# Gate and up of two feed-forward layers: 17 of 22 units as seven half-size products of combined operands, all additions on VectorE

## What was changed

The two SwiGLU layers get a routine of their own on each engine, `ffn_fast`; the third feed-forward layer keeps `ffn`.

Units 0 to 4 stay as they were, but read an input copy in the last 8 chunks of the hidden buffer (`xu_h`, `xu_l`), which also means that the fill ahead of the layer no longer waits for `x_released`. Beside them VectorE and ScalarE build operands for the rest (`operands`): the input scaled by gain and `rstd`, cut in two halves of features (chunks 0 to 3, 4 to 7) and two halves of tokens, and four sums of such quarters per chunk pair, all as high and low parts (`xh`, `xl`, `t_h`, `t_l`).

Each unit from 5 to 21 is then seven products ("pieces") of 4 blocks over 256 tokens, with the sums of Winograd's form of Strassen's method: the four quarters of the unit's weights (512 columns each in `raw`) enter as they are or as one of four sums that VectorE makes (`wsum`, and two in place in `raw`). Each piece's 512 columns of weights are split on their own: `hi` on ScalarE, `lo` on VectorE, into one of 8 slots. Piece (n, 0) is made between pieces (n-1, 4) and (n-1, 5). Results of 256 columns go in turn to the banks 0 to 5. ScalarE copies that of piece 0 to `fork`; the other sums are VectorE's: `gate_left`, `second_sum`, `third_sum`, `right_sums`, `gate_right`, `up_left`. Silu is made in two halves. No multiplication by `rstd` is left in these units.

VectorE and ScalarE make operands 4 pieces ahead of the step they are in (`LEAD`); the first four of a group are made ahead of it.

The order of a layer is now: units 0 to 4; units 5 to 11; the down product over hidden chunks 0 to 11, added to `hT` (6 units of weights); units 12 to 21; the down product over chunks 12 to 21 (5 units). The stream on the host is put in that order; its size is the same.

```diff
+PLAIN, CUT = 5, 12
+GROUPS = ((PLAIN, CUT, "SSSSSSS", (20, 21, 40)), (CUT, FC, "SSSSSSSSSS", (20, 21)))
+def pieces_of(first, last):
+    order = [(first, 0)]
+    for n in range(first, last):
+        early = [(n + 1, 0)] if CUTS.get(n + 1) and n + 1 < last else []
+        if CUTS[n]:
+            order += [(n, 1), (n, 2), (n, 3), (n, 4), *early, (n, 5), (n, 6)]
...
+LEAD = 4
+BANKS = 6
...
 # ScalarE
+                def gate_up(n):
+                    if n < PLAIN - 2:
+                        split_hi(u0 + n + 2)
...
+                def products(first, last):
+                    order = pieces_of(first, last)
+                    for p in range(len(order) + 2):
+                        if p + LEAD < len(order):
+                            hi(*order[p + LEAD])
+                        n, k = order[p - 1] if 0 < p <= len(order) else (None, None)
+                        if k == 0:
+                            copy_out(n)
...
+                        n, k = order[p - 2] if p > 1 else (None, None)
+                        if k == 1:
+                            silu_left(n)
+                        elif k == 5:
+                            silu_right(n)
+                        elif k in LAST:
+                            hidden(n)
+                        if p == len(order) - 3:
+                            act.wait_ge(*piece_done(f, *order[-5]))
+                            split_hi(fast_unit(name, last - 1) + 1)
...
 # VectorE
+                def gated(n):
+                    dve.wait_ge(silu_made, FC * f + n + 1)
+                    if n in GU_UNITS:
+                        dve.wait_ge(gu_made, gu_count(f, n))
...
+                    if f or n:
+                        dve.wait_ge(hid_hi_made, FC * f + n)
+                        dve.wait_ge(hid_lo_made, FC * f + n)
...
+                    dve.tensor_tensor(prod, silu_g, up, ALU.mult).then_inc(prod_made, 1)
...
+                def first_sums(n):
...
+                    dve.tensor_tensor(wsum[:, 0, :], q[2], q[3], ALU.add).then_inc(weights_summed, 1)
+                    dve.wait_ge(weights_summed, fast_count(weights_summed, f, i + 1))
+                    dve.tensor_tensor(wsum[:, 1, :], wsum[:, 0, :], q[0], ALU.subtract).then_inc(weights_summed, 1)
...
+                def lo(n, k):
...
+                    dve.tensor_tensor(wl[:, half, w], source_of(f, n, k), wh[:, half, w].bitcast(F32), ALU.subtract).then_inc(lo_made if k in LAST else part_lo, 1)
+
+                def operand(n, k):
+                    if k == 1:
+                        first_sums(n)
+                    elif k == 2:
+                        difference(n)
+                    elif k == 3:
+                        last_sum(n)
+                    lo(n, k)
...
+                def up_left(n):
+                    dve.wait_ge(*piece_done(f, n, 6))
+                    dve.tensor_tensor(scaled[:, 1, 0:TOK], fork[:, 2, :], result_of(n, 6), ALU.add).then_inc(gu_made, 1)
+
+                def products(first, last):
+                    order = pieces_of(first, last)
+                    for p in range(len(order) + 3):
+                        if p + LEAD < len(order):
+                            operand(*order[p + LEAD])
+                        if p == len(order) - 3:
+                            split_lo(fast_unit(name, last - 1) + 1)
+                        n, k = order[p - 1] if 0 < p <= len(order) else (None, None)
+                        if k == 1:
+                            gate_left(n)
...
+                        elif k == 6:
+                            up_left(n)
+                            gated(n)
...
+                        n, k = order[p - 3] if p > 2 else (None, None)
+                        if k in LAST:
+                            hidden_lo(n)
...
+                for n in range(PLAIN - 1):
+                    gate_up(n)
+                    operands(n)
+                for p in pieces_of(PLAIN, CUT)[:LEAD]:
+                    operand(*p)
+                gate_up(PLAIN - 1)
+                products(PLAIN, CUT)
...
 # TensorE
+                def piece(n, k):
...
+                        pe.wait_ge(part_hi, fast_count(part_hi, f, COUNT[n, k]))
+                        pe.wait_ge(part_lo, fast_count(part_lo, f, COUNT[n, k]))
+                    if (n, k) in RESULTS:
+                        r = RESULTS.index((n, k))
+                        if r < 4:
+                            pe.wait_ge(gu_made, gu_count(f, PLAIN - 1 if (r // 2) == (PLAIN - 1) % 2 else PLAIN - 2))
...
+                        elif r >= BANKS:
+                            pe.wait_ge(*taken(f, *RESULTS[r - BANKS]))
+                    for i in range(4):
+                        blk = slice(w.start + i * P, w.start + (i + 1) * P)
+                        if k < 7:
+                            x_hi, x_lo = operand(k, i)
+                            m = three(result_of(n, k), wh[:, half, blk], wl[:, half, blk], x_hi, x_lo, i == 0, i == 3)
```

More of the change, by code:

```diff
@@ L106, with slots_of, gu_count, fast_unit @@
 ALL_STEPS = PAIRS * STEPS
+FAST = ("ffn0", "ffn1")
+PLAIN, CUT = 5, 12
+TOK = SEQ // 2
+GROUPS = ((PLAIN, CUT, "SSSSSSS", (20, 21, 40)), (CUT, FC, "SSSSSSSSSS", (20, 21)))
+CUTS = {n: kind == "S" for first, _, kinds, _ in GROUPS for n, kind in enumerate(kinds, first)}
+SEVENS = [n for n, cut in CUTS.items() if cut]
+QUARTERS = (7, 8, 9, 10)
+LAST = (6, 10)
+def pieces_of(first, last):
[4 more added lines that the diff above has]
+            order += [(n, 1), (n, 2), (n, 3), (n, 4), *early, (n, 5), (n, 6)]
+        else:
+            order += [(n, 7), (n, 8), (n, 9), *early, (n, 10)]
+    return order
+def slots_of(first, last, skips, slot):
+    slots = {}
+    for i, piece in enumerate(pieces_of(first, last)):
+        slot += skips.count(i)
+        slots[piece] = slot % 8
+        slot += 1
+    return slots
+PIECES = [p for first, last, _, _ in GROUPS for p in pieces_of(first, last)]
+COUNT = {p: sum(k not in LAST for _, k in PIECES[:i + 1]) for i, p in enumerate(PIECES)}
+RESULTS = [p for p in PIECES if p[1] not in (8, 10)]
+GU_UNITS = [*range(PLAIN), *SEVENS]
+LEAD = 4
+BANKS = 6
+def gu_count(f, n):
+    return len(GU_UNITS) * f + GU_UNITS.index(n) + 1
+def fast_unit(name, fc):
+    return U0[name] + (fc if fc < CUT else fc + 6)
+def ends_in(width, i):
+    return [c for c in range(KC) if (width * (c + 1) - 1) // BLOCKS == i]
 def unit_of(i, k):
@@ new lines, in slot_free, with added @@
+        def slot_free(f, n, k):
+            first, last, _, skips = GROUPS[n >= CUT]
+            order, slot = pieces_of(first, last), slot_of(f, n, k)
+            earlier = [p for p in order[:order.index((n, k))] if slot_of(f, *p) == slot]
+            if earlier:
+                return piece_done(f, *earlier[-1])
+            own = slot // 4 == slot_of(f, *order[0]) // 4
+            return units_used, fast_unit(FAST[f], first) - own
+        def added(f, n, i):
+            return combined, fast_count(combined, f, 5 * SEVENS.index(n) + i)
@@ L2251, in _ @@
             out_rest("gdn_out", 7, 4)
-            ffn("ffn0", 0)
+            ffn_fast(0)
             u0 = U0["kv"]
@@ L2433, in _ @@
             out_rest("sb_out")
-            ffn("ffn1", 1)
+            ffn_fast(1)
             u0 = U0["lat"]
```

347 lines of the change are left out of this document (328 added, 19 removed).

## The computation

```python
def swiglu(x, w_gu, w_down):
    g, u = jnp.split(x @ w_gu, 2, axis=-1)
    return (jax.nn.silu(g) * u) @ w_down
...
        h = h + swiglu(rms_norm(h, ffn_norm[layer]), ffn_w_gu[layer], ffn_w_down[layer])
```

## The kernel as it stood

| what | value |
|---|---|
| profiled execution | 2224.36 us |
| its span | 2222.6 us |
| median of three runs | 2224.89 us |
| TensorE busy | 2188.7 us (98%) |
| weight loads busy | 1796.7 us (81%) |
| VectorE busy | 1110.7 us (50%) |
| ScalarE busy | 928.3 us (42%) |
| GpSimd busy | 306.5 us (14%) |
| moved by DMA | 184.35 MB, mean 83 GB/s |

### Profiler output for the unedited kernel

The page is one execution under the profiler, slowest core; times in us unless marked ns, Lnnn a source line. Parts: engine busy times, 40 slices in busy tenths (PEclk is TensorE's granted clock), DMA queues, the critical chain, the costliest instruction groups (busy, mean ns, idle before and its releaser), DMA issues.

```text
span 2222.6 us, 28381 instructions
## 1 busy us (share of the span) xinstructions
PE 2188.7 (98%) x11050; PEld 1796.7 (81%) x11050; DVE 1110.7 (50%) x1416; ACT 928.3 (42%) x1260; POOL 306.5 (14%) x255
## 2 busy tenths in 40 slices
PE   9999999999999999999999999999999999999998
PEld 6788888788888888877888888878778778888887
DVE  6665656454443233455444433266666665555522
ACT  5445554342222234565422222255565554444312
POOL 0111112210000110003200001100111034222211
PEclk9999999999999999999999999999999999999999
DMA  3311111122222222201222222331221222222221
GB/s 138 115 58 39 58 39 39 58 95 97 100 102 97 95 81 91 80 35 40 96 102 103 94 95 95 117 111 58 72 72 39 72 92 98 95 98 104 101 95 57
DMA packets 31630, 184.35 MB, mean 83 GB/s; under 512 B 3104, under 2 KB 7712, under 8 KB 11312
## 3 DMA queue, kind: packets, MB, share of 16 engines
q1 hardware_dynamic: 29520, 175.42, 22.7%
q0 software_dynamic: 2016, 7.60, 1.1%
HBM read 178.78 MB, written 7.37 MB: 84 GB/s over the span
## 4 chain that ended last, share of the span: by engine, by line
PE 93%; DVE 4%; ACT 2%; issue 1%; DMA 0%; POOL 0%; DVEq 0%; SPq 0%; POOLq 0%; ACTq 0%
PE ps L1853 26%; PE ps L1855 25%; PE ps L1854 25%; PE ps L2096 2%; PE ps L2584 1%; PE ps L2090 1%; PE ps L2567 1%; PE ps L2527 1%; PE ps L2359 1%; PE ps L2594 1%; PE ps L2399 1%; PE ps L2117 1%; DVE wl L993 0%; DVE sq L1542 0%; PE ps L2174 0%
## 5 line engine op out<-in xcount | busy, mean ns | idle before, releaser
L1853 PE MATMUL ps<-xh,wh 128*128 128x512 f32 x1872 | 756.9, 404 | 2.8 <-POOL xl L1803 2.1
L1855 PE MATMUL ps<-xh,wl 128*128 128x512 f32 x1872 | 730.7, 390 | 0.0
L1854 PE MATMUL ps<-xl,wh 128*128 128x512 f32 x1872 | 729.6, 390 | 0.0
L382 ACT ACTIVATE wh<-raw 128x2048 fp32r<-128x2048 f32 x142 | 271.8, 1914 | 542.8 <-PE ps L1855 542.5
L993 DVE TENSOR_TENSOR wl<-raw,wh 128x2048 fp32r<-128x2048 f32 x142 | 327.7, 2308 | 319.9 <-ACT wh L382 319.9
L1853 PEld LDWEIGHTS ps<-xh,wh 128*128 128x128 f32 x1872 | 352.0, 188 | 78.7 <-issue 11.6
L1855 PEld LDWEIGHTS ps<-xh,wl 128*128 128x128 f32 x1872 | 351.4, 188 | 75.5
L1854 PEld LDWEIGHTS ps<-xl,wh 128*128 128x128 f32 x1872 | 352.3, 188 | 70.2 <-issue 4.8
L1853 PE MATMUL ps<-hid_h,wh 128*128 128x512 f32 (+1 forms) x550 | 211.9, 385 | 0.0
L1855 PE MATMUL ps<-hid_h,wl 128*128 128x512 f32 (+1 forms) x550 | 210.6, 383 | 0.0
L1854 PE MATMUL ps<-hid_l,wh 128*128 128x512 f32 (+1 forms) x550 | 208.7, 379 | 0.0
(11 more groups left out here) (369 smaller groups left out, 2852.4 us busy)
## 6 DMA issues: line engine op xcount, KB each, us to landing
raw<-in_stream SPq DMA_DIRECT2D x158, 1024.0 KB, 4.8
hankd<-tabd SPq DMA_DIRECT2D x1, 3072.0 KB, 17.7
hank<-hankd POOLq DMA_DIRECT2D x4, 768.0 KB, 5.1
hT<-in_xT SPq DMA_DIRECT2D x4, 512.0 KB, 6.2
keepd<-hT POOLq DMA_DIRECT2D x1, 2048.0 KB, 10.0
hT<-keepd POOLq DMA_DIRECT2D x8, 256.0 KB, 4.8
out<-hT SPq DMA_DIRECT2D x8, 256.0 KB, 2.5
raw<-in_stream SPq DMA_DIRECT2D x2, 512.0 KB, 8.5
```

The source lines that it names most:

```text
L382: act.activation(wh[:, s, :], raw[:, s, :], ACT.Copy).then_inc(hi_made, 1)
L1853: pe.matmul(out, w_hi, a_hi, start=start, stop=False)
L1854: pe.matmul(out, w_hi, a_lo, start=False, stop=False)
L1855: return pe.matmul(out, w_lo, a_hi, start=False, stop=stop)
```

## On the chip

The edit cost 0.60% of the run time.

The changed kernel took **2237.99 us** (median of four runs, 2235.67 to 2238.43) against 2224.59 for the kernel before beside it: a ratio of 1.0060, 95% interval 1.0048 to 1.0072. It is 13.4 us slower. The forecast was 2229.7 us and slower; it named a fall of the clock in the new waits as a rival with 2236 to 2241 us.

A forecast was written before the change was run, and what follows sets the result against it. TensorE bounds the kernel now; VectorE was to bound changed units at 10.87 us each. Seven +4.0 and ten -1.6 us make +2.4 a layer, +4.8 on 2224.89: 2229.7 us, range 2209 to 2246.

The forecast's parts named there:

- a fall of the clock in the new waits: Rival: TensorE's clock halves behind holes, costing 2 to 3 us more per down product; 2236 to 2241 us, chance 0.18.
- VectorE becomes the bound: In a changed unit VectorE's work takes 10.50 us, period 10.87 us with a wait, against TensorE's 9.9 us.
- the sum by parts: VectorE's period in a changed unit: 10.50 us of operations and gaps plus 0.37 us waiting, 10.87 us.
- the wait for ScalarE: Once per changed unit VectorE waits 0.37 us for ScalarE's `hi` of the next unit's piece 6, queued behind `hidden`.
- The rival without any overlap on VectorE: Each VectorE instruction waits until the one ahead has finished: period 12.1 us, about 2266 us, chance 0.04.
- a gap in most pieces: Sign expected inside the groups: TensorE waits in most pieces, released by VectorE's low parts.
- The rival in which the lag is swallowed: Four pieces made ahead hide VectorE's lag from TensorE within a group; period near 10.2 us, 2209 us, chance 0.12.
- the sum, counted on VectorE from the entry to the down product: Group of seven with its hole 80.2 us instead of 76.2; group of ten 107.2 instead of 108.8.
- The waits at the ends: TensorE idles 5.3 us at the first group's entry and about 4 us ahead of each down product, per layer.
- the forecast's tail: VectorE's work after a group's last products, including the down weights' split and bank 4's two sums: 5.7 or 6.5 us.
- cut into 96 and 80 it takes the same 120.6 us: The down product keeps its 176 blocks per layer; cutting it in two was taken to cost nothing.
- forecast +2.4: Change per layer: group of seven +4.0 us, group of ten -1.6 us; +4.8 us for both layers.

The follow-up runs named there:

- the miss with the ten: Last unit of the group of ten changed back to half-size products, against the kernel with three full-size units, reordered ScalarE and VectorE, and rotated banks (2205.7 us): 2207.3 us.
- the kernel with three full-size units and both orders: Changed kernel with three of 17 units full-size, ScalarE's `hidden` one step later, VectorE evacuating unit 4 before unit 5's operands: 2206.4 us, 0.9919 of the kernel before.

## Afterwards

### Why the forecast came out as it did

**VectorE becomes the bound: right.** Without a third of the products the groups kept their length. The period came out at 10.76 us; the sum by parts was 0.1 too high, through the wait for ScalarE (0.29 for 0.37) and the gap behind `up_left` (0.10 for 0.15). With ScalarE reordered it is 10.39, where the forecast had 10.50. The rival without any overlap on VectorE, 12.1 us a period, is out.

**How this shows on TensorE: wrong.** I expected a gap in most pieces, and named a group without a wait as a sign of being wrong. In the middle of the group of seven TensorE ran 457 products in 54.00 us without one, 0.118 us each, while VectorE was 97% busy beside it. The rival in which the lag is swallowed described that stretch better: four pieces made ahead cover 0.8 us of lag a unit for six units. But the lag is only put off. The down product needs VectorE to have finished, and so the sum, counted on VectorE from the entry to the down product, stands: 80.2 us forecast and 80.6 measured, 107.2 and 106.6. With ScalarE reordered the period lay below the 10.4 us from which that rival was to decide, and TensorE still waited 1.73 and 4.32 us ahead of the down products.

**The waits at the ends: right in size.** 5.3, about 4 and about 4 us forecast; 5.04, 3.41 and 4.32 measured. That the two sums that free bank 4 are the last of it was in the forecast's tail; that another order of banks takes 1.2 and 1.7 us away, and that this is nearly free to have, I learned from the miss with the ten.

**The step that failed: "cut into 96 and 80 it takes the same 120.6 us".** It takes 124.2 us in the first layer and 124.7 in the second. With the waits filled by idle products it takes 66.00 + 55.02 = 121.0, where the whole took 120.9 before: 3.2 of the 3.3 us in the first layer are the granted clock behind the waits. I had put this as a rival, because the only fall of the clock in the trace of before stood at the end of the run; priced at 2 to 3 us a down product, it cost 1.6, and 2.1 behind the last wait of the second layer. (Four times 2 to 3 us is 8 to 12, not the 6 to 11 that I added.) At the entry I took it as hidden by the four pieces ahead; idle products there shortened the group of seven by 1.1 us, in the second layer by 1.7. Over both layers the clock is 9.9 of the 13.4 us (9.6 by the stretches), and without it the kernel takes 2228.1 us, 1.6 below the forecast. The Trainium skill (TensorE: Matmul & The Clock Gate, Why this matters for your kernels) warns of idle gaps between bursts of products. The runs agree: the clock fell at each of the waits of 5.0, 3.4 and 4.3 us. The weight I gave this rival, 0.18, was too low for waits that the forecast itself put at 4 to 5 us. That the time still came out just inside the 2222 to 2238 us that I had given to VectorE's period is luck: those bounds held nothing for the 9.9 us of the clock.

**The plain units: 0.3 and 0.5 us missed.** Units 0 to 4 take 55.82 us in both layers, for 55.50 and 55.31 before. Their moving operand now lies in `part_h`, and a product takes 0.229 us there. The price was to be had: in the earlier trace rows the products from `xh` come every 108.80 / 480 = 0.2267 us, while those of the down product from `hid_h` came every 120.87 / 528 = 0.2289. Over five units of 48 products the step makes about 0.5 us. I had costed these units at nothing. Why a product from the one tensor takes longer than from the other, no run shows.

The sum, first layer: forecast +2.4; plain units +0.3, seven with the entry +0.4, ten -0.6, down products +3.3 make +5.8, for 5.9 measured. In the second layer, 7.2 us longer, more of the low clock lay on products: 5.5 us instead of 4.2 behind the entry, where the group of seven with the wait took 81.2 us instead of 80.6, and 4.5 instead of 3.4 behind the last wait, where the down product took 57.1 instead of 56.6.

### What to carry to other kernels

When work moves off the engine that bounds a kernel, add up the receiving engine's queue over a whole group, waits included, and see where its lag comes due: here units that were cheaper on TensorE made the kernel slower, and putting three of 17 back to full size, at the seams between the phases, turned a loss of 0.6% into a gain of 0.5%. Price a wait on TensorE as the wait plus what the clock takes behind it; if it can't be removed, idle products in it are worth trying, sized by a measured duration. Look at which buffer or bank sits at the seam between two phases before reading a wait there as lag.

### What the runs showed of the hardware

- The granted clock fell to 0.50 in or behind TensorE's waits of 5.0, 4.3 and 3.4 us in both layers of the changed kernel, for 3.4 or 6.8 us, of which up to 2.7 us lay within the wait. Behind waits of 2.1 to 2.6 us it fell in some places and not in others: in the kernel with three full-size units and both orders, behind two equal waits of 2.12 us at the entry of the two layers, it fell in the first layer alone. Behind the single waits of 1.73 us ahead of the down products it stayed at 1.00; behind one of 1.79 us in the third block it fell in the profiled execution of the kernel with the banks alone in another order. What decided it there stays open.
- VectorE's operations on two SBUF operands beside a GpSimd sum ended some 0.55 us after that sum's end, and took 1.28 to 1.76 us instead of 0.69.
- A 128-column product of full fp32 operands took 0.223 us (two records of 0.112), nearly as long as one of 512 columns of the split operands, 0.229.
